# Two-layer hybrid encoder on one core: loops for several further expert passes moved to blocks of their own, and the transposes of the second norm moved behind all output products

## The chip, the cores and the metric

One core of one Trainium2 chip. The metric is the device time of one execution in microseconds, as the median of several runs; lower is better. "The profile" is one profiled execution of the kernel before, in which times count from the first instruction.

## The reference

Two encoder layers over 256 tokens of width 1024, all in float32. What matters here:

```python
x = x + concat([y_a, y_b, y_c]) @ w_out[l]        # three token mixers, one output projection
h = rms_norm(x, ffn_norm_w[l])                    # "the second norm"
x = x + hierarchical_moe(h, ...)                  # 32 experts of SwiGLU, two per token
...
hg = h @ w_gate[e]; hu = h @ w_up[e]              # 1024 -> 512, for each expert e
out += (silu(hg) * hu * weight[:, e]) @ w_down[e] # 512 -> 1024
```

Which two experts a token goes to is computed on the chip. The reference sends every token through every expert with weight zero for most; the kernel gathers an expert's own tokens.

## The kernel before

**A layer has two halves.** The first (the mixers, about 150 us) is a list of named steps, `ORDER`. Each of PE, ACT and DVE walks through the list and runs the steps that are its own, so the list is the order of work on each engine; waits are on counters of finished steps. At its end stand the steps that this change moves. `outB.j` (PE, L892, `j` = 0 to 3) adds the last rows of the output product to bank `j`. `xc2.j` (DVE, L1333) adds the residual and writes quarter `j` of `xh`. `sa.j` (ACT, L1084, three quarters) and `sd` (DVE, L1322, the last quarter) sum the squares of the norm. `fT.j` transposes two of eight column blocks of `xh` on PE (L900); ACT (L1182) or DVE (L1516) copies them out of the bank into `hT2`, scaled, and `FT_ON_ACT` says which. `lk.j` (PE, L909) multiplies them by the router's weights. `rs2` (DVE, L1326, L1234 and the nine small instructions up to L1257) takes the inverse root, and `lg` (DVE, from L1522) picks the experts. While `lg` runs, PE adds `x` to the four sums (`seed`, L915) and does filler products (`busy`, L920). Banks 4 to 7 are handed to the steps by a planner that gives each the bank whose last reader stands earliest in `ORDER`.

**The second half is the experts.** PE runs one block of instructions per expert, `pe_expert_n`. An expert is served in passes of 32 tokens. A pass is: gather (L622, 16 matmul records), transposes of the weighted places (L629), hidden product with gate and up (L655, 64 records), down product (L676, 32 records), combine into the four sums (L685, 16 records). An expert with more than 32 tokens needs further passes, whose number is known only on the chip (`more`). Then PE branches out of `pe_expert_n` to a block `pe_extra_n`, which stands behind all the main blocks. For most experts (2 to 30, `own`) that block does the combine of the expert ahead, then a conditional loop for all further passes but one, then the last further pass woven together with the expert's normal pass (so that 128 records of L655 follow each other), and at its end branches either to the next expert's main block or on to the next expert's `pe_extra`, which stands right behind it:

```python
                    if own:
                        with pe.If(more_e > 1):
                            whole(more_e - 1)
```

`whole` is the body of the loop: one further pass by itself. From its loops it has 16 + 2 + 64 + 32 + 16 = 130 matmuls as the trace counts them, each with its weight load, so some 260 instructions beside waits; with one further pass they are jumped over. In the trace further passes are known by the name `ysbx` on their combine.

**Weights** come over SP's queue (SPq, L472 and L482) into a ring of 8 slots of 2 MB in one order for both layers, with three more slots while the experts run. SP waits before each load until PE has used up what the slot held. An expert's three matrices are 6 MB. In layer 0, SP also issues the small parameter loads of layer 1 between the end of `lg` and the load of `spare` (L525), half a matrix that has a place of its own.

Of the kernel before, what the change touches and what calls it, by code (L numbers as in the profile page):

```python
# [108 lines left out]
    rows.2 nm.4 zs.1 seg.4.1 y.1 yq.1 ck.1 zs.2 ya.1 seg.5.0 row.4.1 row.4.0 seg.5.1 cq.0 pT.2 row.5.1 sc.5 oa.0 row.5.0  # L109
    nm.5 pT.3 cq.1 yq.2 y.2 cS.0 oa.1 pT.4 sc.6 ya.2 sc.7 sS cS.1 pT.5 sc.8 nm.6 yn oa.2 sc.9 sc.10 pT.6 nm.7 outA.0  # L110
    outC.0 pT.7 sc.11 outA.1 nm.8 outC.1 sc.12 sc.13 pT.8 nm.9 outA.2 od.0 pT.9 outC.2 od.1 oS.0 oS.1 outA.3 cn outC.3
    outB.0 outB.1 xc2.0 sa.0 xc2.1 fT.0 outB.2 sa.1 xc2.2 fT.1 outB.3 xc2.3 fT.2 lk.0 lk.1 sa.2 fT.3 sd lk.2 lk.3 rs2 lg
    seed busy.0 wt cnt xn2 rank ov route
"""
STEPS = [(name, *map(int, index)) for name, *index in (step.split(".") for step in ORDER.split())]
# [5 lines left out]
          "xT", "xs", "cb", "sa", "xn2", "route"}  # L121


FT_ON_ACT = (3,)


def shared(step):

    return step[0] == "fT"


def on(engine, step):
    if engine == "pe":
        return step[0] in ON_PE
    if shared(step):
        return (step[1] in FT_ON_ACT) == (engine == "act")
    if engine == "dve" and step == ("oS", 0):
# [59 lines left out]
def reader(step):  # L197
    if shared(step):
        return "act" if step[1] in FT_ON_ACT else "dve"
    return "dve" if step[0] in ("xbc", "cq", "aq", "ak", "ck", "cum", "cb", "z", "sc", "y", "sS", "yn", "oS", "cn", "lg", "cnt", "rank", "ov") else "act"  # L200
# [57 lines left out]
def build_encoder(nc, x_in, cols, rows, w_in, w_out, w_router, w_gate, w_up, w_down, final_w, out):  # L258
    with ExitStack() as ctx:
# [165 lines left out]
        def chunk(li, part, n):  # L425

            slot = SLOT_OF[li, part, n]
            return slot, landed[slot], 16 * USES[li, part, n]
# [5 lines left out]
        def passes_before(eng, e):  # L434

            return eng.value_load(more[0:1, NE + e:NE + e + 1], min_val=0, max_val=DEPTH * 2 * SEQ // SLOTS)

        def extra_passes(eng, e):
            return eng.value_load(more[0:1, e:e + 1], min_val=0, max_val=MORE)
# [174 lines left out]
        def _(pe):  # L614
# [3 lines left out]
            def gather(S, picks):  # L618

                for t in range(TT):  # L620
                    for j in range(NQ):
                        last = mm(b_prep[j * SLOTS:(j + 1) * SLOTS, 0:DQ], picks[:, t, :], xh[:, t, j * DQ:(j + 1) * DQ],  # L622
                                  start=(t == 0), stop=(t == TT - 1))
                last.then_inc(S["gather_mm"], 1)

            def places(S, weighted):

                for t in range(TT):
                    last = tr(b_places[:, t * P:(t + 1) * P], weighted[:, t, :], ident[:, :])  # L629
                last.then_inc(S["places_mm"], 1)  # L630
# [28 lines left out]
            def down(S, li, e):  # L659

                slot, signal, count = chunk(li, "down", e)
                if e == NE - 1:
                    pe.wait_ge(last_down_half, 16 * (li + 1))
                elif e == SPARE_E:
                    pe.wait_ge(spare_landed, 16 * (li + 1))
                else:
                    pe.wait_ge(signal, count)
                for c in range(FC):
                    if e == SPARE_E and e < NE - 1 and c == FC // 2:
                        pe.wait_ge(signal, count)  # L670
                    w = spare if e == SPARE_E and c < FC // 2 else ring[:, slot, :]
                    if e == NE - 1 and c == FC // 2:
                        pe.wait_ge(signal, count)
                    for j in range(NQ):
                        o = c * D + j * DQ
                        last = mm(b_y[j * SLOTS:(j + 1) * SLOTS, 0:DQ], actT[:, c * SLOTS:(c + 1) * SLOTS],  # L676
                                  w[:, o:o + DQ], start=(c == 0), stop=(c == FC - 1))
                last.then_inc(S["down_mm"], 1)

            def combine(S, places_, y):  # L680

                for t in range(TT):
                    for j in range(NQ):
                        r = slice(j * SLOTS, (j + 1) * SLOTS)
                        last = mm(ps[j][:, t * DQ:(t + 1) * DQ], places_[r, t, :], y[r, :],  # L685
                                  start=False, stop=False, skip_group_check=True)
                last.then_inc(S["combined"], 1)

            for li in range(DEPTH):
# [15 lines left out]
                for s in steps:  # L705
# [21 lines left out]
                    elif kind in ("xbc", "cq", "aq", "ak", "ck"):  # L727
# [3 lines left out]
                        for k in range(KC):  # L731
                            if s == HT_USERS[0]:
                                pe.wait_ge(done["act"], nth(li, "act", ("xT", k // 2)))
                                if k == HALF:
                                    _, rest_landed, count = chunk(li, "in", 0)
# [67 lines left out]
                    elif kind == "y":  # L803
# [3 lines left out]
                        for d, src, blocks, t0 in ((0, 0, slice(0, 2), 0), (0, 1, slice(2, 3), P), (1, 0, slice(0, 1), 0), (1, 1, slice(1, 3), 0)):  # L807
                            n = (blocks.stop - blocks.start) * P
# [21 lines left out]
                    elif kind == "cn":  # L830
                        n = 2 * TT * 2
# [69 lines left out]
                    elif kind == "lk":  # L901
                        pe.wait_ge(wr_ready, (li + 1) * 16)
                        n = NG + NE
# [44 lines left out]
                for e in range(NE):  # L948
                    n = first + e + 1
# [30 lines left out]

            last_at = nc.cur_bb
            pe.br("pe_experts_over")
            for li in range(DEPTH):
                for e in range(NE):
                    n = li * NE + e + 1
                    nc.switch_bb(f"pe_extra_{n}", parent=left_at[n])
                    more_e = extra_passes(pe, e)
                    prev = passes_before(pe, e)
                    own = 2 <= e < NE - 1
                    if own:  # L990
                        pe.wait_ge(M["y_copied"], n - 1)
                        pe.wait_ge(M["places_copied"], n - 1)
                        combine(M, PwT[(e - 1) % 2], ysb)
                    def whole(count):
                        with pe.Fori(0, count) as j:
                            i = prev + j + 1
                            pe.wait_ge(V["prep_ready"], 2 * i)
                            gather(V, Pb[(e + 1) % 2])
                            if n > 1:
                                pe.wait_ge(M["places_copied"], n - 1 if e == 0 else n)  # L1000
                            places(V, Pw[(e + 1) % 2])
                            pe.wait_ge(V["places_copied"], i)
                            pe.wait_ge(V["xg_ready"], i)
                            hidden(V, xg[(e + 1) % 2], li, e)
                            if n > 1:
                                pe.wait_ge(M["y_copied"], n - 1)
                            pe.wait_ge(V["actT_ready"], i)
                            down(V, li, e)
                            pe.wait_ge(V["y_copied"], i)
                            combine(V, PwTx, ysbx)  # L1010

                    if own:
                        with pe.If(more_e > 1):
                            whole(more_e - 1)
                    else:
                        whole(more_e)
                    if not own:
                        pe.br(f"pe_expert_{n}")
                        continue

                    i = prev + more_e
                    pe.wait_ge(V["prep_ready"], 2 * i)
                    gather(V, Pb[(e + 1) % 2])
                    pe.wait_ge(M["places_copied"], n)
                    places(V, Pw[(e + 1) % 2])
                    pe.wait_ge(V["places_copied"], i)
                    pe.wait_ge(V["xg_ready"], i)
                    hidden(V, xg[(e + 1) % 2], li, e)
                    pe.wait_ge(M["xg_ready"], n)
                    hidden(M, xg[e % 2], li, e)  # L1030
                    pe.wait_ge(V["actT_ready"], i)
                    down(V, li, e)
                    pe.wait_ge(M["prep_ready"], 2 * n + 1)
                    gather(M, Pb[(e + 1) % 2])
                    pe.wait_ge(V["y_copied"], i)
                    combine(V, PwTx, ysbx)
                    pe.wait_ge(M["actT_ready"], n)
                    down(M, li, e)
                    pe.wait_ge(M["prep_ready"], 2 * n + 2)
                    places(M, Pw[(e + 1) % 2])  # L1040
                    pe.br_lt(extra_passes(pe, e + 1), 1, on_true=f"pe_expert_{n + 1}", on_false=f"pe_extra_{n + 1}")
            nc.switch_bb("pe_experts_over", parent=last_at)


        @block.scalar
        def _(act):
# [18 lines left out]
            for li in range(DEPTH):  # L1065
# [3 lines left out]
                for s in STEPS:  # L1069
# [107 lines left out]
                    elif kind == "fT":  # L1177
                        if s[1] == min(FT_ON_ACT):
                            act.wait_ge(router_ready, (li + 1) * 16 * NROUTER)
# [38 lines left out]
        def _(dve):  # L1218
# [79 lines left out]
            for li in range(DEPTH):  # L1298
                if li > 0:
                    dve.wait_ge(sums_read_act, 2 * li)  # L1300
                for s in STEPS:
# [60 lines left out]
                    elif kind == "dt":  # L1362

                        n = 2 * S_H
# [30 lines left out]
                    elif kind == "dta":  # L1395
                        dve.wait_ge(done["act"], nth(li, "act", ("dta",)))
                        n = 2 * S_H
# [23 lines left out]
                    elif kind == "cum":  # L1421
                        n = 2 * S_H
# [80 lines left out]
                    elif kind == "oS":  # L1503
                        n = 2 * TT * 2
# [4 lines left out]
                            last = v.scalar_tensor_tensor(mixT[:, 2 * REP + c, :], yc[:, c, :], slwc[:, 0:1], bank[:, c * SEQ:(c + 1) * SEQ],  # L1509
                                                          ALU.mult, ALU.mult)  # L1510
                    elif kind == "fT":
                        if s[1] == 0:
                            dve.wait_ge(router_ready, (li + 1) * 16 * NROUTER)
                        for a in range(2):
                            k = 2 * s[1] + a
# [2 lines left out]
                    elif kind == "lg":  # L1518
                        n = NG + NE
# [83 lines left out]
                for e in range(NE):  # L1603
                    n = first + e + 1
                    more_e = extra_passes(dve, e)
                    with dve.If(more_e > 0):
                        prev = passes_before(dve, e)
# [66 lines left out]
```

## Time and profile before

| | us |
|---|---|
| median of 3 runs (1199.80 to 1205.29) | 1201.63 |
| the profiled execution, whole time | 1198.57 |
| its span, first to last instruction | 1196.8 |
| busy in the span: PE matmul / DVE / ACT | 935.2 / 358.3 / 200.7 |

The whole time of the profiled execution is 1.8 us above its span, and 3.1 us below the median of the runs. Layer 0's mixers end at about 154 us and its experts at 611 us; layer 1's mixers end at about 758 us. PE's busy share is high but its matmuls are short, and its idle time is named by what ended it: "issue" means that the profile shows nothing that it waited for. Idle time counts only where PE is what the end waits for, so the rate of the weight transfers is to be read beside it.

### The profile page before, as it was taken

Reading aid. Unit: us, or ns where it says so; the run is one execution under the profiler, and the core shown is the slowest. Engines: PE = TensorE matmul, PEld = TensorE weight load, DVE = VectorE, ACT = ScalarE, POOL = GpSimd, SP = SyncE. Lnnn points to the kernel's source line nnn. Section 1 sums busy time; section 2 is a strip of 40 time slices with the busy share of each in tenths; the row PEclk is TensorE's granted clock in tenths of the full one; section 3 lists DMA queues with packets and bytes.
Section 4 is the critical chain, followed back from the end, with each engine's and each line's share of the span. In section 5 each row is a group of like instructions: output and inputs, shape, how many; then the busy total and the mean of one; then the engine's idle time right before and its main releaser. Section 6 shows DMA issues by size and latency. Waiting matters only on the chain.

```text
span 1196.8 us, 26498 instructions
## 1 busy us (share of the span) xinstructions
PE 935.2 (78%) x11016; PEld 595.8 (50%) x11016; DVE 358.3 (30%) x1173; ACT 200.7 (17%) x596; POOL 14.2 (1%) x38
## 2 busy tenths in 40 slices
PE   7999998666586687689679999995766766675875
PEld 6877854333343343345358778553433433333442
DVE  4666532111121122123136664431111111111213
ACT  2365211000000000011022762110000000000001
POOL 2000002000000000000000000000000000000000
PEclk9999999888897898889899999998778788878887
DMA  9933599999999987699999343999999999999995
GB/s 343 386 144 142 208 365 428 429 429 430 427 427 428 427 324 325 292 363 429 425 401 411 124 162 109 426 428 429 432 429 429 429 429 429 429 429 427 431 425 208
DMA packets 50935, 436.40 MB, mean 365 GB/s; under 512 B 9440, under 2 KB 13792, under 8 KB 24672
## 3 DMA queue, kind: packets, MB, share of 16 engines
q1 hardware_dynamic: 50784, 434.26, 87.2%
q8 instruction: 110, 1.80, 0.5%
q14 instruction: 41, 0.34, 0.1%
HBM read 433.20 MB, written 1.05 MB: 363 GB/s over the span
## 4 chain that ended last, share of the span: by engine, by line
PE 53%; DMA 35%; issue 6%; DVE 3%; ACT 1%; SPq 1%; DVEq 1%; ACTq 0%
DMA ring<-in_w_up 32%; PE ps L655 15%; PE ps L748 8%; PE ps L676 7%; PE ps L892 4%; PE ps L685 4%; PE ps L622 4%; DMA ring<-in_w_down 3%; PE ps L764 2%; PE ps L753 1%; PE ps L629 1%; PE ps L643 1%; SPq L472 1%; PE ps L859 1%; PE ps L811 1%
## 5 line engine op out<-in xcount | busy, mean ns | idle before, releaser
L655 PE MATMUL ps<-ring,xg 128*32 128x256 f32 x4352 | 322.5, 461 | 176.5 <-DMA ring<-in_w_up 153.0
L655 PEld LDWEIGHTS ps<-ring,xg 128*32 128x32 f32 x4352 | 176.0, 132 | 307.8 <-issue 250.3
L1283 DVE SCALAR_TENSOR_TENSOR th<-th,ps 128x128 f32<-128x128 f32 x72 | 20.8, 289 | 570.6 <-ACT th L1055 570.6
L676 PE MATMUL ps<-ring,actT 128*32 128x256 f32 x2272 | 137.7, 382 | 3.3 <-issue 1.6
L1055 ACT ACTIVATE th<-ps 128x128 f32<-128x128 f32 x72 | 19.9, 277 | 482.9 <-PE ps L655 451.7
L676 PEld LDWEIGHTS ps<-ring,actT 128*32 128x32 f32 x2272 | 67.7, 109 | 62.7 <-DVE actT L1287 22.0
L622 PE MATMUL ps<-xh,Pb 128*32 128x256 f32 x1152 | 81.9, 399 | 20.5 <-issue 19.8
L685 PE MATMUL ps<-ysb,PwT 32*128 32x256 f32 x992 | 74.8, 417 | 27.6 <-issue 26.4
L748 PE MATMUL ps<-hT,ring 128*128 128x256 f32 x416 | 93.3, 381 | 0.8 <-ACT hT L1092 0.8
L748 PEld LDWEIGHTS ps<-hT,ring 128*128 128x128 f32 x416 | 77.8, 190 | 14.0 <-issue 3.5
L685 PEld LDWEIGHTS ps<-ysb,PwT 32*128 32x128 f32 x992 | 47.3, 192 | 53.6 <-issue 50.2
L622 PEld LDWEIGHTS ps<-xh,Pb 128*32 128x32 f32 x1152 | 39.3, 113 | 48.1 <-issue 28.1
L1059 ACT ACTIVATE ysb<-ps 128x256 f32<-128x256 f32 x64 | 24.6, 384 | 223.8 <-PE ps L676 223.8
L892 PE MATMUL ps<-ring,hT 128*128 128x256 f32 x256 | 58.4, 381 | 0.0
L1293 DVE STREAM_TRANSPOSE xg<-ps 128x256 f32<-128x256 f32 x72 | 29.9, 415 | 74.9 <-PE ps L622 74.9
L892 PEld LDWEIGHTS ps<-ring,hT 128*128 128x128 f32 x256 | 47.4, 190 | 6.3 <-issue 0.3
L629 PE MATMUL ps<-ident,Pw 128*128 128x128 f32 x144 | 33.3, 315 | 0.0
L1269 DVE TENSOR_TENSOR Pw<-Pb,W 128x256 f32<-128x256 f32 x72 | 30.6, 425 | 6.7
L1295 DVE TENSOR_TENSOR xg<-xg,fnw 128x256 f32<-128x256 f32 x72 | 30.7, 426 | 5.7 <-issue 0.4
L1154 ACT ACTIVATE pbuf<-pbuf,low 128x256 f32<-128x256 f32 x56 | 28.0, 502 | 25.2 <-DVE low L1466 24.4
L1287 DVE STREAM_TRANSPOSE actT<-th 128x128 f32<-128x128 f32 x72 | 29.4, 408 | 5.9 <-issue 0.6
L629 PEld LDWEIGHTS ps<-ident,Pw 128*128 128x128 f32 x144 | 15.1, 146 | 32.2 <-DVE Pw L1269 16.5
(266 smaller groups left out, 698.0 us busy)
## 6 DMA issues: line engine op xcount, KB each, us to landing
ring<-in_w_down SPq DMA_DIRECT2D x60, 2048.0 KB, 38.5
ring<-in_w_gate SPq DMA_DIRECT2D x60, 2048.0 KB, 43.0
ring<-in_w_up SPq DMA_DIRECT2D x60, 2048.0 KB, 44.6
ring<-in_w_in SPq DMA_DIRECT2D x6, 2048.0 KB, 15.2
ring<-in_w_out SPq DMA_DIRECT2D x4, 2048.0 KB, 18.2
ring<-in_w_gate SPq DMA_DIRECT2D x8, 1024.0 KB, 26.3
ring<-in_w_up SPq DMA_DIRECT2D x8, 1024.0 KB, 28.5
ring<-in_w_in SPq DMA_DIRECT2D x6, 1024.0 KB, 16.6
```

The source lines that it names most:

```text
L622: last = mm(b_prep[j * SLOTS:(j + 1) * SLOTS, 0:DQ], picks[:, t, :], xh[:, t, j * DQ:(j + 1) * DQ], start=(t == 0), stop=(t == TT - 1))
L629: last = tr(b_places[:, t * P:(t + 1) * P], weighted[:, t, :], ident[:, :])
L655: last = mm(to[j * SLOTS:(j + 1) * SLOTS, :], tokens[:, k, :], ring[:, low:high + 1:high - low, o:o + GQ], start=(k == 0), stop=(k == KC - 1))
L676: last = mm(b_y[j * SLOTS:(j + 1) * SLOTS, 0:DQ], actT[:, c * SLOTS:(c + 1) * SLOTS], w[:, o:o + DQ], start=(c == 0), stop=(c == FC - 1))
L685: last = mm(ps[j][:, t * DQ:(t + 1) * DQ], places_[r, t, :], y[r, :], start=False, stop=False, skip_group_check=True)
L748: last = mm(bank[:, 0:SEQ], lhs, hT[:, k, :], start=(k == 0), stop=(k == KC - 1))
L892: last = mm(bank[:, t * DQ:(t + 1) * DQ], mixT[:, c, t * P:(t + 1) * P], w_half[c // OUT_ROWS][:, c % OUT_ROWS, j * DQ:(j + 1) * DQ], star ...
L1154: last = A(pb[:, t, :], pb[:, t, :], ACT.Exp, bias=low[:, u, t:t + 1], scale=-1.0, accum_out=den[:, u, t:t + 1])
L1269: return v.tensor_tensor(weighted[:, :, :].rearrange("p t (j s) -> p t j s", j=NQ), picks[:, :, :].unsqueeze(2).broadcast_to(four), W[:, : ...
L1287: v.transpose(actT[:, :].rearrange("p (c s) -> p c s", c=FC), th[:, :].rearrange("p (q c) -> p c q", c=FC)).then_inc(S["actT_ready"], 1)
L1293: v.transpose(to[:, :, :], b_prep[:, 0:DQ].rearrange("p (q k) -> p k q", k=KC))
L1295: v.tensor_tensor(to[:, :, :], to[:, :, :], fnw[:, :].unsqueeze(2).broadcast_to([P, KC, SLOTS]), ALU.mult).then_inc(S["xg_ready"], 1)
```

## The change

Two edits. The first takes `whole` out of the line: `pe_extra_n` branches, by the number of further passes, either on to a block `pe_last_n` that follows directly, or to `pe_several_n`, which stands behind all the `pe_extra` blocks and branches back to `pe_last_n`. The default arguments keep `whole`'s values, as it is now called after the loop. The second edit changes the tail of `ORDER`, lets ACT copy `fT.0` and `fT.1` too, and moves a wait on early parameter loads with DVE's first such copy.

```diff
-    outB.0 outB.1 xc2.0 sa.0 xc2.1 fT.0 outB.2 sa.1 xc2.2 fT.1 outB.3 xc2.3 fT.2 lk.0 lk.1 sa.2 fT.3 sd lk.2 lk.3 rs2 lg
+    outB.0 outB.1 xc2.0 sa.0 outB.2 xc2.1 sa.1 outB.3 xc2.2 sa.2 xc2.3 fT.0 fT.1 sd fT.2 fT.3 lk.0 lk.1 lk.2 lk.3 rs2 lg
     seed busy.0 wt cnt xn2 rank ov route
...
-FT_ON_ACT = (3,)
+FT_ON_ACT = (0, 1, 3)
...
             pe.br("pe_experts_over")
+            several = []
...
-                    def whole(count):
+                    def whole(count, e=e, n=n, li=li, prev=prev):
...
                     if own:
-                        with pe.If(more_e > 1):
-                            whole(more_e - 1)
+                        pe.br_lt(more_e, 2, on_true=f"pe_last_{n}", on_false=f"pe_several_{n}")
+                        asked_at = nc.cur_bb
+                        several.append((n, asked_at, whole, more_e))
+                        nc.switch_bb(f"pe_last_{n}", parent=asked_at)
...
+            for n, asked_at, whole, more_e in several:
+                nc.switch_bb(f"pe_several_{n}", parent=asked_at)
+                whole(more_e - 1)
+                pe.br(f"pe_last_{n}")
...
                     elif kind == "fT":
-                        if s[1] == 0:
+                        if s[1] == 2:
                             dve.wait_ge(router_ready, (li + 1) * 16 * NROUTER)
```

## Rows read from the trace of the kernel before

**Rows 1.** Page, the span in 40 slices: GB/s moved in each slice of 29.92 us.

```profile
GB/s 343 386 144 142 208 365 428 429 429 430 427 427 428 427 324 325 292 363 429 425 401 411 124 162 109 426 428 429 432 429 429 429 429 429 429 429 427 431 425 208
```

**Rows 2.** The chain that ended last, two of its pieces: start us, us, what.

```profile
260.58 48.58 DMA ring<-in_w_up
309.30 5.35 PE ps L655 x64
```

**Rows 3.** Combines of further passes, all: count, ns min/median/max, first and last start.

```profile
L685 PE MATMUL ps<-ysbx,PwTx x128: 374/374/478, 343.5 to 1126.4; 32*128 32x256 f32 x128
```

**Rows 4.** Timeline of PE, 325 to 371 us: start, us, [idle before it, releaser].

```profile
325.01 2.09 PE L685 MATMUL ps<-ysb,PwT 32*128 32x256 f32 x16 [6.20 <-issue]
329.22 1.94 PE L622 MATMUL ps<-xh,Pb 128*32 128x256 f32 x16 [2.12 <-issue]
...
346.77 2.37 PE L655 MATMUL ps<-ring,xg 128*32 128x256 f32 x40
351.89 1.50 PE L655 MATMUL ps<-ring,xg 128*32 128x256 f32 x24 [2.76 <-issue]
...
364.57 2.09 PE L685 MATMUL ps<-ysb,PwT 32*128 32x256 f32 x16 [7.00 <-issue]
370.75 1.94 PE L622 MATMUL ps<-xh,Pb 128*32 128x256 f32 x16 [4.09 <-issue]
```

**Rows 5.** Timeline of PE, 387 to 463 us.

```profile
387.67 1.15 PE L685 MATMUL ps<-ysb,PwT 32*128 32x256 f32 x16 [0.39 <-ACT ysb L1059]
393.91 1.93 PE L622 MATMUL ps<-xh,Pb 128*32 128x256 f32 x16 [5.10 <-issue]
...
411.31 1.15 PE L685 MATMUL ps<-ysb,PwT 32*128 32x256 f32 x16 [0.51 <-ACT PwT L1063]
...
431.73 1.15 PE L685 MATMUL ps<-ysb,PwT 32*128 32x256 f32 x16 [0.34 <-ACT ysb L1059]
...
456.50 1.68 PE L655 MATMUL ps<-ring,xg 128*32 128x256 f32 x10 [4.78 <-issue]
462.30 5.28 PE L655 MATMUL ps<-ring,xg 128*32 128x256 f32 x51 [4.12 <-issue]
```

**Rows 6.** Timeline of PE, 486 to 527 us.

```profile
486.41 2.09 PE L685 MATMUL ps<-ysb,PwT 32*128 32x256 f32 x16 [6.68 <-issue]
488.43 1.94 PE L622 MATMUL ps<-xh,Pb 128*32 128x256 f32 x16
...
491.49 3.87 PE L655 MATMUL ps<-ring,xg 128*32 128x256 f32 x64 [0.50 <-ACT PwTx L1063]
...
499.38 1.15 PE L685 MATMUL ps<-ysbx,PwTx 32*128 32x256 f32 x16 [0.49 <-ACT ysbx L1059]
...
502.65 7.11 PE L655 MATMUL ps<-ring,xg 128*32 128x256 f32 x128 [0.75 <-ACT PwTx L1063]
...
520.42 5.89 PE L655 MATMUL ps<-ring,xg 128*32 128x256 f32 x64 [4.76 <-issue]
```

**Rows 7.** Timeline of PE at the end of layer 0's mixers.

```profile
134.45 1.89 PE L892 MATMUL ps<-ring,hT 128*128 128x256 f32 x8
...
136.61 1.89 PE L892 MATMUL ps<-ring,hT 128*128 128x256 f32 x8
```

**Rows 8.** Timeline of DVE, ACT and SPq there.

```profile
138.54 0.69 DVE L1333 TENSOR_TENSOR xh<-ps,x 128x512 f32<-128x512 f32 x1 [0.50 <-PE ps L892]
139.33 0.88 DVE L1516 TENSOR_SCALAR hT<-ps,fnk 128x256 f32<-128x256 f32 x2
...
141.16 0.84 ACT L1182 ACTIVATE hT<-ps,fnk 128x256 f32<-128x256 f32 x2 [3.14 <-PE ps L900]
...
157.72 0.58 SPq L525 DMA_DIRECT2D spare<-in_w_down  x1
```

**Rows 9.** Busy time in two stretches; the last two numbers are DMA share and GB/s.

```profile
156.00:158.00 2.00, 2.00 (x44) 1.17 (x36) 1.12 (x4) 0.00 (x0) 0.00 (x0) 1.00 0.21 1
742.00:744.00 2.00, 2.00 (x14) 1.77 (x13) 1.40 (x4) 0.91 (x4) 0.00 (x0) 1.00 0.21 90
```

## The prediction

> **What bounds the kernel now.** I read first the page's row of GB/s [rows 1], to see where the weight transfers run at their full rate and where they don't. Full is about 428. Three stretches are lower. Two are the mixers of each layer, at about 100 to 155 us and 658 to 755 us: the ring is full there, SP waits for PE to free slots, and the end waits for PE. The third lies in the middle of layer 0's experts: the four slices from 419 to 538 us moved 324, 325, 292 and 363 GB/s. Against 428 they lack 24, 24, 32 and 15%, 0.95 of a slice of 29.92 us in all, or 28.5 us of transfer time. Everywhere else in the experts, layer 1's included, the rate is full.
>
> The chain of what ended last [rows 2] shows the change from one to the other: until 309.30 us PE waits for a transfer of `w_up`, after that the chain runs on PE. In a stretch without further passes PE is ahead of the transfers: an expert is 6 MB, which at 428 GB/s takes 14.7 us (6.29 MB in powers of ten), and PE needs less for one pass. A further pass makes PE the slower one. It falls behind, the ring fills within some 100 us, and SP then loads only as PE frees. The last lack of rate ends at about 530 us. So PE's time between 309 and 530 us is what the end of layer 0 waits for, one for one, until as much as those 28.5 us has been taken out of it. Before that bound is reached no saving on PE there is hidden.
>
> The timeline of PE shows what it does in that stretch. There are 128 records of the combine of further passes [rows 3], 16 each, so 8 further passes. I name the experts by the time at which `pe_extra` begins: A 325.01 and B 364.57 [rows 4]; C 387.67, D 411.31 and E 431.73 [rows 5], which follow from B without a return between them; F 486.41 [rows 6], which has two further passes, as its hidden product comes once with 64 records (491.49) and once with 128 (502.65); and one in layer 1, G, whose own combine is the last of rows 3. So seven experts have them, six with one and one with two, five of the six in the PE-bound stretch. PE's stops of kind "issue" stand at the jumps: 6.20, 7.00 and 6.68 us into A, B and F; 2.12, 4.09 and 5.10 us between the combine and the gather of A, B and C, where the conditional loop is jumped over (D and E have one such each); and on the way back nothing at 346.77 but 2.76 us after 40 records, 4.78 and 4.12 after E, 4.76 after F. F, which walks through the loop instead of jumping, has no stop between combine and gather [rows 6].
>
> **First edit, what it saves.** What an unbroken pass costs is in F's second one. From its combine at 499.38 through gather, hidden and down products to the end at 515.66 (520.42 less 4.76) it takes 16.28 us [rows 6]; it is the same block of instructions, entered without a jump, which is what `pe_last_n` behind a branch to the next instruction will be. That such a branch costs nothing shows on entry to C, D and E, where the branch is to the block right behind and PE waits 0.39, 0.51 and 0.34 us for ACT alone [rows 5]. Against it, start to start: C took 411.31 - 387.67 = 23.64, D 431.73 - 411.31 = 20.42, and E, up to the stop behind it (456.50 - 4.78 = 451.72), 19.99. With 0.4 us for the wait ahead of the next combine in C and D, the excess is 6.96 + 3.74 + 3.71 = 14.4 us. It is more than the three stops, because records after a stop run slower; that goes too.
>
> A and B come in from a far jump, so they stay slow at first. F's first part gives that: from combine to hidden product 5.08 us (491.49 - 486.41). With the rest of the unbroken pass (515.66 - 502.65 = 13.01) and, as an estimate, 0.5 for slow records beyond these, a pass should take 18.6. A took 346.77 - 325.01 = 21.8, less 18.6 is 3.2; B took 387.67 - 0.4 - 364.57 = 22.7, less 18.6 is 4.1. Together 7.3. The bounds are 0 (the stop isn't at the jump but at the next stretch of code that has to arrive, and comes a little later instead) and 7.3. F suggests the upper one, while rows 4 show that code arrives in pieces 4 to 6 us apart after a far jump (329.22 after 325.01, 370.75 after 364.57), which may strike within the pass. I take off 1 us each: 5.3. Sum of the savings 19.7.
>
> **First edit, what it costs.** F now leaves for `pe_several` and returns. The way out is a jump to code not run before, as those into A, B and F are; their stops are 6.20 to 7.00 us, and the smallest stop at a forward jump is A's 2.12. I take 6.5, the like of which it is. In the far block, 260 instructions long, the next piece of code may be late by up to 4 to 6 us, as at 329.22 and 370.75; I take 1. The return is to instructions just behind ones run a pass ago. The bounds are 0 (A's return at 346.77, which found its code at once although PE had run over 500 other instructions since) and 8.9 (E's return, 4.78 + 4.12). It is nearest to A's, as little was run since, so I take 1.5. The 64 hidden records took 3.87 us at 491.49 and 5.89 after the stop of 4.76; half of this difference, 1.0, is added. Sum 10.0, with ends at 2 and 20 (7.0 + 4 + 8.9). Behind PE in those 10 us are DVE and ACT, which have only this pass to serve, and SP, whose loads are the point of the count.
>
> A rule of the Trainium skill speaks against my figure for the return: "Runtime: NRT & Kernel Launch", section on instruction fetch mechanics, says that the code store is refilled in blocks of 256 instructions, and that a taken branch to outside a window of two such blocks waits for a transfer. By that rule the return to `pe_last_n` behind 260 other instructions would stop PE, and F would cost 15 or more. The return at 346.77 without a stop disagrees with a window of two; the same section also gives PE four times the store of other engines, with which that row agrees.
>
> In layer 1, G loses its stop as A does, but the slices from 1077 us on are at 427 and 431 GB/s [rows 1]: PE has room there, and I count nothing. The three experts of each layer that aren't `own` keep their code, and none of the seven is one of them. PE's main blocks neither move nor change length. MoE together: 19.7 - 10.0 = 9.7 us.
>
> **Second edit.** `outB.2` and `outB.3` start 2.16 us apart (134.45, 136.61), of which 8 records at the pitch of the 28 ahead of them need 1.73; the rest, 0.43, is `fT.1`, and as much is `fT.0` ahead of `outB.2` [rows 7]. With both behind, `outB.3` ends 0.87 us sooner, and with it SP's next loads and `xc2.3` (138.54) on DVE [rows 8]. DVE then does `sd` while PE transposes, then `fT.2` (0.88), then `rs2`: the same two in the other order, the same sum, perhaps 0.05 of waiting. ACT gets `fT.0` and `fT.1` at 0.84 us each [rows 8]. It used to stand idle for 3.14 us ahead of `fT.3` at 141.16, and the two take 1.7 of these; with PE's part of `fT.3` no longer behind eight matmuls of `lk`, `fT.3` ends about 1 us sooner. `lg` needs that and `rs2`, so the gain is that of DVE, 0.8. If ACT were late by more than 1 us, this gain would go, and no more. The banks of `fT.0` to `fT.3` are four different ones, last read long before, so no wait is new. In layer 0 the transfers stand still at 156 to 158 us (1 GB/s, [rows 9]) until SP comes to `spare` at 157.72, behind its parameter loads, which start when `lg` ends: 0.8 sooner. In layer 1 the hole is at 742 to 744 us (90 GB/s), ended by the slot that `outB.3` frees: 0.87 sooner. Both move all later transfers: 1.7 us, between 0 and 2.5.
>
> **Sum.** 9.7 + 1.7 = 11.4 us. The profiled execution took 1198.57 us; 1187.2 is what it would take. It lies 3.1 us below the median of the runs, 1201.63, so I predict 1190.3 for the median after. Less than 0.5%, or 6 us, can't be told from no change here.
>
> **Rivals.**
> 1. *F's detour costs its upper bound*, both ways stopping for two pieces of code, 20 us. E's return and the skill's window of two blocks speak for it, A's return against it. Gain 19.7 - 20 + 1.7 = 1.4: 1200.2, no change.
> 2. *F's detour is cheap*: a short stop out (2.1, as in A) and none back, and A and B keep their full 7.3. Gain 21.7 - 4 + 1.7 = 19.4; together with middle cases 16 to 19: 1184.
> 3. *The saving is hidden*: some transfer, not PE, ends the stretch, and only the second edit counts. The four low slices [rows 1] speak against it. 1199.9.
> 4. *Slower*: the stops behind the combine belong to code arriving late in a run of passes, not to the jump, so C, D and E stop just as long, now after the branch, while F pays 10 to 20 more. 1.7 less than 10 to 20 gives 1209.9 to 1220. It decides against the change as soon as less than 8.3 of the 19.7 us is realised at F's middle price. Against it: F's second pass and the 128-record stretches run through over 500 instructions without a stop.
>
> **How the numbers follow.** Forecast (gain 6 to 15 us, 1186.5 to 1195.6): 0.53. Rival 2: 0.19. Rival 1: 0.16. Rival 3: 0.05. Rival 4: 0.07. Faster by over 0.5% is the forecast and rival 2, 0.72; within it are rivals 1 and 3, 0.21; slower is 0.07. The range leaves out rival 4 and the tails of 1 and 2: 1182 to 1201.
>
> **What the profile after should show.** The gathers of A to E and G follow their combines with no "issue" stop of over 0.5 us; C, D and E take 16 to 17 us each; F shows two new stops, of about 6.5 us after its combine and a smaller one ahead of its second gather. The low slices of GB/s are fewer or less low, 19 us lacking instead of 28.5. `outB.0` to `outB.3` follow each other in 28 + 16 records, and layer 1's first pass starts 0.8 us sooner after its mixers begin. The prediction is wrong if a stop reappears inside C, D or E, if F takes over 15 us more, or if the slices after 538 us are no longer full.

## The result and the profile after

| us | before | after |
|---|---|---|
| median of 4 runs | 1200.95 | 1188.37 |
| lowest to highest | 1199.80 to 1205.29 | 1185.08 to 1188.39 |
| profiled execution, whole time | 1198.57 | 1188.38 |
| its span | 1196.8 | 1186.3 |

The ratio of the times is 0.9882, with a 95% interval of 0.9852 to 0.9912: 12.6 us faster by the medians, 10.2 by the two profiled executions.

The page's row of GB/s in slices of 29.66 us, which answers to [rows 1]:

```profile
GB/s 343 380 156 143 184 369 427 430 428 429 430 428 428 427 428 427 168 400 428 426 399 374 143 143 157 428 428 430 429 429 431 428 429 430 429 430 428 427 427 214
```

The low stretch in layer 0's experts has shrunk from four slices to two, 168 and 400. Against 428 they lack 0.67 of a slice, 20 us, where before it was 28.5. It is short now, but deep, and it stands around F, from its second stop on.

The timeline of PE after, from A to the return behind F, which answers to [rows 4 to 6] (start us, us, what, idle before it and what ended that):

```profile
326.41 2.09 PE L685 MATMUL ps<-ysb,PwT 32*128 32x256 f32 x16 [6.62 <-issue]
328.43 1.93 PE L622 MATMUL ps<-xh,Pb 128*32 128x256 f32 x16
...
346.06 2.37 PE L655 MATMUL ps<-ring,xg 128*32 128x256 f32 x40
350.86 1.81 PE L655 MATMUL ps<-ring,xg 128*32 128x256 f32 x24 [2.43 <-issue]
...
365.03 2.09 PE L685 MATMUL ps<-ysb,PwT 32*128 32x256 f32 x16 [6.87 <-issue]
367.05 1.94 PE L622 MATMUL ps<-xh,Pb 128*32 128x256 f32 x16
...
383.46 1.15 PE L685 MATMUL ps<-ysb,PwT 32*128 32x256 f32 x16 [0.34 <-ACT ysb L1066]
384.53 1.07 PE L622 MATMUL ps<-xh,Pb 128*32 128x256 f32 x16
...
400.06 1.15 PE L685 MATMUL ps<-ysb,PwT 32*128 32x256 f32 x16 [0.33 <-ACT ysb L1066]
...
416.67 1.15 PE L685 MATMUL ps<-ysb,PwT 32*128 32x256 f32 x16 [0.33 <-ACT ysb L1066]
...
438.00 1.88 PE L655 MATMUL ps<-ring,xg 128*32 128x256 f32 x10 [5.05 <-issue]
...
466.94 2.09 PE L685 MATMUL ps<-ysb,PwT 32*128 32x256 f32 x16 [6.48 <-issue]
473.52 1.93 PE L622 MATMUL ps<-xh,Pb 128*32 128x256 f32 x14 [4.49 <-issue]
479.06 1.01 PE L622 MATMUL ps<-xh,Pb 128*32 128x256 f32 x2 [3.61 <-issue]
...
481.16 5.55 PE L655 MATMUL ps<-ring,xg 128*32 128x256 f32 x64 [0.47 <-ACT PwTx L1070]
...
490.75 1.15 PE L685 MATMUL ps<-ysbx,PwTx 32*128 32x256 f32 x16 [0.49 <-ACT ysbx L1066]
491.83 1.07 PE L622 MATMUL ps<-xh,Pb 128*32 128x256 f32 x16
...
512.49 5.25 PE L655 MATMUL ps<-ring,xg 128*32 128x256 f32 x64 [5.46 <-issue]
```

The stops between combine (L685) and gather (L622) are gone in A to E. Measured as in the prediction, from `pe_extra` to the next block:

| us | A | B | C | D | E | F |
|---|---|---|---|---|---|---|
| before | 21.8 | 23.1 | 23.6 | 20.4 | 20.0 | 29.3 |
| after | 19.7 | 18.4 | 16.6 | 16.6 | 16.3 | 40.1 |

A to E save 21.3 us and F loses 10.8. G, in layer 1, has lost its stop of 2.11 us too: its gather follows at 1095.86 in stride on the combine at 1093.84. F has two new stops, 4.49 us ahead of its gather and 3.61 us after 14 of the gather's 16 records. Behind the loop there is none: at 490.75 stands the last combine inside it, and the gather of `pe_last`, reached by the jump back, follows in stride at 491.83.

PE's way from the last wait for a transfer to the end of F was 515.66 - 309.30 = 206.4 us [rows 2, 6] and is 507.03 - 309.66 = 197.4 (507.03 is 512.49 less 5.46; the start is that of the answering record). That is 9.0 less, not 10.5: the way into A and from A to B took 2.2 longer in this execution, that from E to F 0.7 less.

The end of the mixers, layer 1, on PE, which answers to the pattern of [rows 7] and to L643, the first expert's hidden product:

```profile
724.14 9.77 PE L892 MATMUL ps<-ring,hT 128*128 128x256 f32 x44
733.74 1.91 PE L900 MATMUL ps<-ident,xh 128*128 128x128 f32 x16
735.48 3.66 PE L909 MATMUL ps<-wr,hT 128*128 128x36 f32 x32
738.98 3.70 PE L915 MATMUL ps<-x,ident 128*128 128x256 f32 x16
...
748.68 3.66 PE L643 MATMUL ps<-ring,xg 128*32 128x256 f32 x64
```

From the start of this run of L892 to that of L643 it is 24.54 us; before, the same stretch went from 732.97 to 758.17, 25.20.

### The profile page after: what moved, and what is told of

It is laid out like the page before. It is cut to its first block, busy times and chain, and to the rows that moved or that the text cites. A ratio compares the mean times of both kernels' runs of the same rounds, so it can differ in the third digit from the quotient of the medians.

```text
span 1186.3 us, 26499 instructions
## 1 busy us (share of the span) xinstructions
PE 934.9 (79%) x11016; PEld 601.0 (51%) x11016; DVE 354.6 (30%) x1165; ACT 203.8 (17%) x604; POOL 14.0 (1%) x38
## 4 chain that ended last, share of the span: by engine, by line
PE 54%; DMA 36%; issue 5%; DVE 2%; ACT 1%; SPq 1%; DVEq 0%; ACTq 0%
DMA ring<-in_w_up 32%; PE ps L655 15%; PE ps L748 8%; PE ps L676 7%; PE ps L892 5%; PE ps L685 4%; PE ps L622 4%; DMA ring<-in_w_down 3%; PE ps L764 2%; PE ps L753 1%; PE ps L629 1%; PE ps L643 1%; SPq L472 1%; PE ps L811 1%; PE ps L859 1%
## 5 line engine op out<-in xcount | busy, mean ns | idle before, releaser
L655 PE MATMUL ps<-ring,xg 128*32 128x256 f32 x4352 | 321.3, 461 | 180.1 <-DMA ring<-in_w_up 158.3
L655 PEld LDWEIGHTS ps<-ring,xg 128*32 128x32 f32 x4352 | 177.0, 132 | 308.4 <-issue 252.7
L685 PE MATMUL ps<-ysb,PwT 32*128 32x256 f32 x992 | 75.8, 422 | 27.4 <-issue 26.4
L748 PE MATMUL ps<-hT,ring 128*128 128x256 f32 x416 | 94.3, 385 | 0.8 <-ACT hT L1099 0.8
L622 PE MATMUL ps<-xh,Pb 128*32 128x256 f32 x1152 | 82.2, 398 | 9.8 <-issue 9.0
L748 PEld LDWEIGHTS ps<-hT,ring 128*128 128x128 f32 x416 | 79.1, 193 | 13.8 <-issue 3.1
L685 PEld LDWEIGHTS ps<-ysb,PwT 32*128 32x128 f32 x992 | 48.1, 196 | 54.0 <-issue 50.7
L622 PEld LDWEIGHTS ps<-xh,Pb 128*32 128x32 f32 x1152 | 39.7, 114 | 37.8 <-issue 18.0
L892 PE MATMUL ps<-ring,hT 128*128 128x256 f32 x256 | 57.8, 382 | 0.2 <-ACT hT L1178 0.2
L892 PEld LDWEIGHTS ps<-ring,hT 128*128 128x128 f32 x256 | 47.8, 191 | 6.7 <-ACT hT L1178 0.4
## 6 DMA issues: line engine op xcount, KB each, us to landing
ring<-in_w_in SPq DMA_DIRECT2D x6, 1024.0 KB, 16.4
```

The source lines that it names most:

```text
L655: last = mm(to[j * SLOTS:(j + 1) * SLOTS, :], tokens[:, k, :], ring[:, low:high + 1:high - low, o:o + GQ], start=(k == 0), stop=(k == KC - 1))
L748: last = mm(bank[:, 0:SEQ], lhs, hT[:, k, :], start=(k == 0), stop=(k == KC - 1))
L892: last = mm(bank[:, t * DQ:(t + 1) * DQ], mixT[:, c, t * P:(t + 1) * P], w_half[c // OUT_ROWS][:, c % OUT_ROWS, j * DQ:(j + 1) * DQ], star ...
```

## The experiments

For each, F's time and so on are read from its own trace as above. The letters of the experts are those of the prediction. A time from a single run has no interval.

**The first edit alone.** The kernel after, with order and copies of the kernel before.

```diff
-    ... outB.2 xc2.1 sa.1 outB.3 xc2.2 sa.2 xc2.3 fT.0 fT.1 sd fT.2 fT.3 lk.0 lk.1 lk.2 lk.3 rs2 lg
+    ... xc2.1 fT.0 outB.2 sa.1 xc2.2 fT.1 outB.3 xc2.3 fT.2 lk.0 lk.1 sa.2 fT.3 sd lk.2 lk.3 rs2 lg
-FT_ON_ACT = (0, 1, 3)
+FT_ON_ACT = (3,)
```

> The first edit alone, order of steps as before. Theory: it carries nearly all of the gain, because PE's chain through the five first experts with a further pass gets shorter by what its trace shows (21.3 us from the five) and F longer by 10.8, net some 9 to 10.5 us: ratio to the kernel before 0.991 to 0.993, about 1190.5 us, and C and D take 16.6 us each, F about 40 from combine to end. Rival, that the reordered transposes bring most of it by keeping PE ahead when the experts start: under 4 us, 1197 or more.

Measured: 1187.48 us, ratio 0.9882 (0.9860 to 0.9904), the same as both edits together. C and D take 16.6 us and F 39.9. The first edit is the gain, somewhat more than expected of it. A takes 18.0 us here, against 19.7 with both edits: its 128 records of L655 took 7.11 us instead of 8.75, so that a part of A's saving differs from one execution to the next.

**The second edit alone.**

```diff
-FT_ON_ACT = (3,)
+FT_ON_ACT = (0, 1, 3)
```

(and the order with it)

> The second edit alone (order and the copies moved to ACT), the loop of further passes in line as before. Theory: from the first output product to the first expert's hidden product it saves 0.65 us in each layer, as in the changed kernel's trace, and the transfers restart 0.9 us sooner; 1.3 to 1.8 us in all, ratio about 0.9987, not to be told from no change by the median; stops of 2 to 5 us after the combines of A to E as before. Rival as for the other half: 4 us or more, 1197 or less.

Measured: 1200.21 us against 1201.64, ratio 0.9994 (0.9976 to 1.0012), no change that can be told. The trace has the expected 24.54 us in layer 1 (735.73 to 760.27), and its stops after the combines are those of the kernel before in kind: 2.50, 4.29, 4.88, 4.72 and 1.10 us. In layer 0 the stretch from that run of L892 to L643 takes 26.2 us instead of 26.9. But in the run of the first edit alone, with the old order, it took 25.5: there the seeding ran at full clock, 3.70 us where the kernel before took 5.07. Mean granted clock and transfers while the seeding runs, first in the kernel after, then in that run (the last three numbers: granted clock, DMA share, GB/s):

```profile
144.00:148.00 4.00, 4.00 (x13) 3.36 (x14) 2.94 (x15) 2.29 (x3) 0.00 (x0) 0.61 1.01 434
```

```profile
143.00:147.00 4.00, 4.00 (x20) 3.54 (x20) 2.99 (x17) 2.29 (x3) 0.00 (x0) 1.00 1.02 438
```

At 0.61 on the mean, mostly the lower of the two levels (1.2 GHz), PE did 13 records there, at 1.00 (2.4 GHz) 20. The gain of 0.7 us is smaller than what the clock gives or takes from run to run.

**F's loop in line.** F (layer 0, expert 22) keeps the form of the kernel before; this knows the inputs, and is a probe, not a general version.

```diff
-                    if own:
+                    if own and (li, e) == (0, 22):
+                        with pe.If(more_e > 1):
+                            whole(more_e - 1)
+                    elif own:
```

> The changed kernel, but for the one expert of layer 0 that has two further passes (F) the loop stands in line as in the kernel before; all others as changed. Theory: F falls from 40.1 us back to 29.3, and as the transfers still lack 20 us of full rate around F, PE's time there is the end's one for one: 10.8 us less, 1177.5 us. Rival, that the transfers take over as the bound or the next stretch takes the time back: less than 4 us, 1184.5 or more.

Measured: 1180.08 us, ratio 0.9805 (0.9778 to 0.9831), 8.3 below the kernel after. F takes 32.9 us, not 29.3, so 7.2 of the 10.8 came back on PE:

```profile
466.65 2.09 PE L685 MATMUL ps<-ysb,PwT 32*128 32x256 f32 x16 [6.53 <-issue]
468.67 1.06 PE L622 MATMUL ps<-xh,Pb 128*32 128x256 f32 x3
470.70 1.92 PE L622 MATMUL ps<-xh,Pb 128*32 128x256 f32 x13 [0.98 <-issue]
...
473.72 5.46 PE L655 MATMUL ps<-ring,xg 128*32 128x256 f32 x64 [0.48 <-ACT PwTx L1073]
```

The stop has shrunk to 0.98 us but has not gone, and the records behind it stay slow longer (5.46 us for 64, against 3.87 in [rows 6]). The expected 10.8 us were missed for this reason; what PE did save arrived at the end in full, within the spread of the runs (1176.87 to 1182.32).

**Less to jump over.** The kernel before, but the loop's body is cut. F's first further pass then computes only part of its sums; all other passes are whole.

```diff
-                            hidden(V, xg[(e + 1) % 2], li, e)
+                            hidden(V, xg[(e + 1) % 2], li, e, 1 if own else KC)
-                            down(V, li, e)
+                            down(V, li, e, 1 if own else FC)
```

> The kernel before with the in-line loop's body cut to 100 instructions from 260: the hidden product of that body takes one of its eight steps and the down product one of four, so that F's first further pass computes only part of its sums; A to E and G compute all. Theory: the stop after a combine is the arrival of code that lies too far ahead, so with 160 instructions less to jump over it shrinks to under 1 us in C, D and E (16.6 to 17.5 us each). Rival, that the taken branch itself or the conditional's own work costs the time: the stops of 5.1 and 2.7 us stay.

Measured: 1175.17 us in a single run (F is shorter too, by the work left out). All stops after the combines are gone, with the conditional and its jump still there:

```profile
383.00 1.15 PE L685 MATMUL ps<-ysb,PwT 32*128 32x256 f32 x16 [0.36 <-ACT ysb L1059]
386.27 7.11 PE L655 MATMUL ps<-ring,xg 128*32 128x256 f32 x128 [0.75 <-ACT PwTx L1063]
399.78 1.15 PE L685 MATMUL ps<-ysb,PwT 32*128 32x256 f32 x16 [0.50 <-ACT PwT L1063]
```

So it is not the branch that costs, it is the distance. The shorter bodies also put every block behind them into another place, but a lucky place five times over is unlikely: with 260 instructions there was a stop in all five in the kernel before, and again in all five in the run of the second edit alone. The same with 196 instructions in the body (5 of 8 and 3 of 4 steps):

> As the earlier run with the shortened body, but with 196 instructions in it (five of eight steps of the hidden product, three of four of the down product; F's first further pass computes only that part of its sums). Theory, if the next piece of 256 instructions is always there or on its way: a jump over 196 mostly lands in it, so the stops in C, D and E are under 1.5 us each, and at least one is none. Rival, that only what follows the jump closely is there: stops of 2.5 to 5 us as with 260.

Measured: 1203.37 us in a single run. Stops of 2.48, 2.13, 3.74 and 3.88 us in A to D, and in E none at the jump but one within the gather:

```profile
434.26 1.15 PE L685 MATMUL ps<-ysb,PwT 32*128 32x256 f32 x16 [0.34 <-ACT ysb L1059]
435.34 0.63 PE L622 MATMUL ps<-xh,Pb 128*32 128x256 f32 x7
440.71 1.44 PE L622 MATMUL ps<-xh,Pb 128*32 128x256 f32 x9 [4.74 <-issue]
```

The theory that a jump of under 256 mostly lands in code that is there has failed. The rival had stops of 2.5 to 5 us; four are there with 2.1 to 3.9, and the fifth stands seven records further on. What lies 100 instructions ahead was there, what lies 196 ahead was not, or ran out just behind the target.

The pages of the profile show the code itself being moved, by a queue of kind "instruction" (packets, MB, share). In the kernel before, the kernel after, and the runs with 196 and with 100 instructions:

```profile
q8 instruction: 110, 1.80, 0.5%
q8 instruction: 104, 1.70, 0.5%
q8 instruction: 112, 1.84, 0.6%
q8 instruction: 103, 1.69, 0.5%
```

A packet there holds 16.4 KB on the mean in all four, so code does come in pieces, and this queue's are of about that size. The three kernels with stops at the skipped loops moved 110 to 112 of them, all nine others 103 to 105. (A second such queue moved 41 packets in each.) Which engine's code a piece holds, and when it came, the page does not say.

**A delay where PE sets the end, and one where it doesn't.** The gather is repeated ten times more into the same place, in C's further pass, or in G's.

```diff
-                for t in range(TT):
+                for t in list(range(TT)) * times:
...
-                    gather(V, Pb[(e + 1) % 2])
+                    gather(V, Pb[(e + 1) % 2], 11 if (li, e) == (0, 17) else 1)    # G: (1, 26)
```

> The changed kernel with the gather of C's further pass (layer 0) done eleven times over into the same place, the same values each time: 160 more records, some 9.9 us more on PE, nowhere else. Theory: in this stretch PE is what the end waits for, so all of it arrives at the end: 1198 us, 9 to 10 us above the changed kernel's 1188.4. Rival, that the transfers' low rate is only partly PE's doing: 5 us or less.

> The same eleven gathers in G's further pass (layer 1). Theory: the transfers run at full rate there and PE has room, so nothing of the 9.9 us arrives: 1188.4 us, within 1 us of the changed kernel. Rival, that the chain runs through PE here as well, as the list of what ended last has it around 1100 us: 5 us or more.

Measured: 1193.48 us (ratio 0.9928, 0.9906 to 0.9951) with the delay in C, 1184.51 (0.9873, 0.9827 to 0.9918) in G. Both missed, by 4 us in the same direction. In both traces F had one stop, not two, and took 34.5 and 34.1 us: the 320 new instructions lie ahead of F's far block and move it. With the delay in C, the starts of C and of D, and F's combine, gather and return:

```profile
379.82 1.15 PE L685 MATMUL ps<-ysb,PwT 32*128 32x256 f32 x16 [0.35 <-ACT ysb L1066]
...
405.06 1.15 PE L685 MATMUL ps<-ysb,PwT 32*128 32x256 f32 x16 [0.33 <-ACT ysb L1066]
...
472.67 2.09 PE L685 MATMUL ps<-ysb,PwT 32*128 32x256 f32 x16 [6.46 <-issue]
479.08 1.93 PE L622 MATMUL ps<-xh,Pb 128*32 128x256 f32 x16 [4.33 <-issue]
...
512.89 6.35 PE L655 MATMUL ps<-ring,xg 128*32 128x256 f32 x64 [5.76 <-issue]
```
Between the two kernels, which have equally many instructions in the same places but for where the repeats stand, the difference is 9.0 us, and C took 25.2 us instead of 16.6, 8.6 more. So a microsecond on PE in the stretch of C arrives whole, within the spread of the runs, some 3 us either way. That nothing arrives from the stretch of G is seen against the run below that has the same 320 instructions and doesn't execute them: 1184.5 us with the delay, 1183.3 without.

**Where the far block lies.** Two tests of that. First, F's far block ahead of the others:

```diff
-            for n, asked_at, whole, more_e in several:
+            for n, asked_at, whole, more_e in sorted(several, key=lambda s: s[0] != 23):
```

> The changed kernel with F's far block put ahead of the other far blocks, so that its place within the fetched pieces of code is another; nothing else. Theory: the stop of 4.5 us on the way out stays (4 to 7 us), as the jump is still to code not fetched, while the second stop, 3.6 us after 14 records of the gather, moves to another record of the pass, and where more than 5 us of work lie ahead of it, it is gone: F takes 36.5 to 40 us. Rival, that the second stop has to do with the loop's own work (counting, waits on register values): it stays where it is, after 14 records.

Measured: 1187.15 us in a single run, F 40.3 us. The second stop has moved:

```profile
472.58 1.07 PE L622 MATMUL ps<-xh,Pb 128*32 128x256 f32 x6 [4.45 <-issue]
477.84 1.86 PE L622 MATMUL ps<-xh,Pb 128*32 128x256 f32 x10 [4.18 <-issue]
```

It stands after 6 records, not 14, which the rival, the loop's own work, can't give, and the second part still starts 5.3 us after the first (5.5 in the kernel after). F's time is just outside the expected 36.5 to 40 us. Then the 320 instructions without anyone running them, in layer 1's expert 30:

> The changed kernel with the ten repeated gathers put into the block of layer 1's expert 30, which no run enters with these inputs: the same 320 instructions of code ahead of the far blocks as in the two delayed runs, none of them executed. Theory: what made those two faster than their share is that F's far block lies otherwise in the pieces of 256 and its second stop is gone; so here too F takes 34 to 34.5 us instead of 40.1, and the time is 1184.5 us, 4 below the changed kernel, with A to E unchanged. Rival, that the faster of them profited from the repeated gathers (a busier PE) or by chance: F at 40 and 1188.4 us.

Measured: 1183.28 us, ratio 0.9839 (0.9795 to 0.9882), 5.1 below the kernel after. F takes 34.4 us:

```profile
474.11 1.94 PE L622 MATMUL ps<-xh,Pb 128*32 128x256 f32 x16 [4.50 <-issue]
477.15 4.49 PE L655 MATMUL ps<-ring,xg 128*32 128x256 f32 x64 [0.49 <-ACT PwTx L1070]
```

The stop of the jump stays, the second is gone, and the records behind recover sooner. 5.7 us on PE for code that never runs.

**The new order with the copies on DVE.**

```diff
-FT_ON_ACT = (0, 1, 3)
+FT_ON_ACT = (3,)
```

> The changed kernel with its new order, but the copies of the first three transposes on DVE as before (only the fourth on ACT). Theory: DVE is what the end of the mixers waits for; it now has two more copies of 0.88 us between the last residual and the inverse root, so from the last chunk of output products to layer 1's first hidden product it takes 26.3 us instead of the changed kernel's 24.54 and the earlier 25.20. Rival, that PE or the loads set this stretch: 25.2 or less.

Measured: 1199.83 us in a single run. From the run of L892 to L643 in layer 1 it takes 27.7 us (731.79 to 759.46), 3.1 more than in the kernel after. DVE's copies stand in front of the sum of squares:

```profile
742.45 1.84 DVE L1523 TENSOR_SCALAR hT<-ps,fnk 128x256 f32<-128x256 f32 x4 [0.16 <-PE ps L900]
744.39 0.43 DVE L1329 SCALAR_TENSOR_TENSOR squares<-xh 128x256 f32<-128x256 f32 x1
```

On PE this makes the seeding start 1.44 us later in the stretch (16.28 us into it, not 14.84), most of the expected 1.8; the other 1.69 us is the seeding itself, 5.39 us instead of 3.70, at the lower clock in layer 1 too (0.58 of full on the mean from 748 to 752 us). In layer 0 it was 29.7 us instead of 26.2. The two stretches make 6.6 of the 11.5 us; this execution also took 3.5 us more from the last wait for a transfer before A to the end of F, spread over that stretch, and I leave open why.

## Why the prediction was right

1190.3 us was forecast and 1188.4 came, within the likeliest case's own range.

**The bound was read rightly.** That PE's time between 309 and 530 us is the end's, one for one, was taken from four slices of GB/s and a list of the chain. The two delays show it: 9.0 us at the end for 8.6 on PE in C. So does F in line, 8.3 for 7.2. That G counts nothing is shown by the other delay. All twelve traces agree: the end of F lies anywhere from 493.5 to 519.4 us in them, and from there to the end of the execution it takes 680.8 to 685.5 us in each, 682.9 before and 681.4 after.

**What the first edit saves: 19.7 forecast, 21.3 measured.** C, D and E came out at 16.6, 16.6 and 16.3 us, where F's second pass had given 16.28 and a wait of 0.4. A and B saved 2.1 and 4.7, 6.8 in all, where the bounds were 0 and 7.3. The 2 us taken off for code arriving late within the pass were mostly not needed. That the stops were the jump's and not the branch's is shown by the body of 100 instructions.

**What F's detour costs: 10.0 forecast, 10.8 measured, by other parts.** The way out was put at 6.5 in one stop and 1 for late code; it was 4.5 and 3.6, a stop for each of two parts of code, which makes 8.1. The return was put at 1.5 and cost nothing, as A's row had suggested and contrary to a window of two pieces as the Trainium skill has it ("Runtime: NRT & Kernel Launch", section on instruction fetch mechanics). Slower records of the hidden product were put at 1.0 and are 1.7 (5.55 us for the 64 instead of 3.87). The gather, torn in two by the second stop, takes 1.0 more beside its stops, which was not in the sum. A smaller stop ahead of the second gather, which the prediction wanted to see, did not come; both stops fell on the first.

That the sum of F came out is luck. The place of F's block was unlucky: 320 idle instructions ahead of it make F 5.7 us less, and the time is then 1183.3 us, below the range that was given. The prediction had the danger, late code up to 4 to 6 us, and priced it at 1; where the code behind the jump's target breaks off, which decides between nothing and 3.6 us, it could not tell from its rows.

**The second edit: 1.7 forecast, at most 1.3 measured in the traces, and not to be told in the times.** `outB.3` ends 0.87 us sooner as forecast, and the first hidden product starts 0.66 sooner in layer 1. The step that fell short is the one that gave the gain as DVE's, 0.8: it looked at DVE and at `fT.3`, and left out PE's own `lk` and seeding, which have to be over before the experts are counted. All four `lk` now run as 32 records in a row, 3.66 us, behind the transposes, and the seeding starts at 738.98, 14.84 us into the stretch, against 15.16 before (748.13 us), 0.3 sooner. PE's filler then ends just when the experts are chosen: DVE has finished at 744.40, the counting (L925) starts at 744.76 behind the filler. So 0.2 of the 0.87 us is PE's. The run without the ACT copies (27.7 us in layer 1, against 25.20 in the old order) shows that the new order stands only with them; 1.7 us of that are the clock's.

**The profile's times.** Between the two profiled executions it is 10.2 us, where 11.4 was forecast; the 12.6 between the medians are more because the one before was 2.4 us below its median and the one after at its own. Of them, PE's stretch with F shows 9.0, the mixers' ends up to 1.3. The profiled execution after began with 1.3 us against it: its first 48 records of L748 took 11.74 us instead of 10.77, in code that is the same in both.

What stays open: how far ahead of PE its code is kept. 100 instructions were there, 196 and 260 were not. A return to a main block found its code at once after some 520 instructions in A, but not after 780 in F or 2080 from B to E [rows 4 to 6] (two for each matmul record run since). The runs fit code that comes in pieces, each some 5 us behind the last after a jump, with old pieces kept for a while. Which pieces are kept was not tried, nor whether the stops would be shorter with the weight transfers at rest.

## What to carry to other kernels

Code that rarely runs belongs out of the line where it is jumped over in the stretch that sets the end; look for "issue" stops behind a branch, and take the price of the unbroken path from a place in the same trace where the path is walked through. Price the detour of those who do need the rare code, not in one stop but in two, and add the slower matmuls behind them; here one expert took back half of what five had gained. Before comparing two kernels that differ in code size, check whether a stop has merely moved, as 320 instructions that never ran were worth 5 us.

## What was not expected of the hardware

- A stop at a far jump can be followed by a second: 4.49 and 3.61 us in F, the two parts starting 5.5 us apart (5.3 in the run with the other place). It came after 14 records or after 6, as the block's place was changed, and not at all with 320 instructions more ahead of it; that a piece of code ends there is inferred from this, not seen. The transfers of weights ran at full rate meanwhile (415 and 417 GB/s during the two stops).
- A forward jump over 100 instructions cost no stop in five places, one over 196 cost 2.1 to 3.9 us in four and moved a stop of 4.7 us behind the target in the fifth.
- Behind a stop of 4 to 7 us the granted clock was at the lower level, 1.2 GHz: 0.50 from 365 to 367 us behind B's jump, from 467 to 469 behind F's, and from 473.5 to 475.5 behind the next stop. The seeding, too, ran at 1.2 or at 2.4 GHz in layer 0 in different kernels with the same code there, 5.1 us for 16 records in the kernel before and 3.7 with the first edit alone.
